# A weight stream with rows 5 KB apart in HBM and fewer blocks under way at its end

**Trace summary.** One profiled execution on the slowest core, in us unless ns is written; L12 is line 12 of the kernel. 1 busy time (PEld: TensorE's weight loads), 2 busy tenths in 40 slices (PEclk: granted clock), 3 DMA queues, 4 the chain that ended last, 5 costly groups with the idle time before them and its releaser, 6 DMA issues.

```text
span 499.1 us, 7229 instructions; the slowest of 8 cores (497.0 to 499.1 us)
## 1 busy us (share of the span) xinstructions
PE 460.5 (92%) x3034; PEld 275.9 (55%) x3034; DVE 146.2 (29%) x231; ACT 147.2 (29%) x245; POOL 18.7 (4%) x19
## 2 busy tenths in 40 slices
PE   1999999999999997999999979999998999998764
PEld 0857572663556554766665628888887333332222
DVE  2546505933331245342221471000100111020012
ACT  4544627413322152332221252423324000011013
POOL 5000000090000000000000000000000000000000
PEclk9999999999999998999999999999999999999998
DMA  8999999999999999999999999999999999999981
GB/s 232 343 331 324 318 338 327 329 327 337 326 317 344 327 326 331 324 339 323 337 315 336 325 332 328 330 334 313 340 331 337 317 342 327 322 336 341 321 299 61
DMA packets 44647, 159.59 MB, mean 320 GB/s; under 512 B 5268, under 2 KB 5526, under 8 KB 44616
## 3 DMA queue, kind: packets, MB, share of 16 engines
q1 hardware_dynamic: 44456, 158.86, 97.0%
q10 hardware_dynamic: 160, 0.28, 0.1%
HBM read 158.58 MB, written 0.54 MB: 319 GB/s over the span
## 4 chain that ended last, share of the span: by engine, by line
PE 76%; DMA 12%; DVE 6%; ACT 3%; issue 2%; SPq 0%; DVEq 0%; ACTq 0%
PE bank L818 28%; PE bank L808 12%; PE bank L809 11%; DMA raw<-in_w_stream 11%; PE bank L810 11%; PE bank L944 6%; PE bank L888 2%; PE bank L978 2%; DMA cols_sb<-in_cols 1%; ACT k_swap L1219 1%; DVE slot L1319 1%; PE bank L951 1%; DVE slot L1313 1%; ACT slot L1126 1%; PE bank L1015 1%
## 5 line engine op out<-in xcount | busy, mean ns | idle before, releaser
L818 PE MATMUL bank<-raw,h 128*64 128x512 f32 x256 | 118.8, 603 | 0.8 <-ACT t_ga L1173 0.8
L819 PE MATMUL bank<-raw,h 128*64 128x512 f32 x256 | 118.8, 603 | 0.0
L818 PEld LDWEIGHTS bank<-raw,h 128*64 128x64 f32 x256 | 32.4, 138 | 60.5 <-issue 58.8
L808 PE MATMUL bank<-slot,slot 128*128 128x512 f32 x128 | 52.4, 409 | 13.0 <-DVE slot L1319 13.0
L809 PE MATMUL bank<-slot,slot 128*128 128x512 f32 x128 | 50.5, 395 | 0.0
L1313 DVE SCALAR_TENSOR_TENSOR slot<-raw,cols_sb,slot 128x512 fp32r<-128x512 f32 x48 | 34.8, 767 | 53.1 <-ACT slot L1121 53.1
L810 PE MATMUL bank<-slot,slot 128*128 128x512 f32 x128 | 50.3, 393 | 0.0
L1319 DVE TENSOR_TENSOR slot<-raw,slot 128x1024 fp32r<-128x1024 f32 x24 | 30.7, 1279 | 60.2 <-ACT slot L1126 59.7
L1121 ACT ACTIVATE slot<-raw,cols_sb 128x512 fp32r<-128x512 f32 x48 | 32.0, 715 | 53.0 <-PE bank L810 46.9
L818 PE MATMUL bank<-raw,x_f 128*64 128x256 f32 (+1 forms) x96 | 33.2, 463 | 10.7 <-DMA raw<-in_w_stream 10.5
L808 PEld LDWEIGHTS bank<-slot,slot 128*128 128x128 f32 x128 | 24.4, 191 | 29.2 <-issue 22.8
(11 more groups left out here) (166 smaller groups left out, 601.6 us busy)
## 6 DMA issues: line engine op xcount, KB each, us to landing
raw<-in_w_stream SPq DMA_DIRECT2D x292, 512.0 KB, 19.0
raw<-in_x_t SPq DMA_DIRECT2D x8, 512.0 KB, 15.0
x_row<-in_x_tok SPq DMA_DIRECT2D x1, 512.0 KB, 6.5
turn_sb<-in_c_turn SPq DMA_DIRECT2D x2, 128.0 KB, 16.0
table<-bias_row SPq DMA_DIRECT2D x8, 32.0 KB, 12.3
out<-ple SPq DMA_DIRECT2D x1, 256.0 KB, 2.4
out<-ple ACTq DMA_DIRECT2D x1, 256.0 KB, 2.9
onehot<-in_c_onehot SPq DMA_DIRECT2D x1, 66.0 KB
```

The source lines that it names most:

```text
L808: pe.matmul(acc, st_hi, mv_hi, start=first, stop=False)
L818: pe.matmul(acc[0:OWN, :], st, left, start=first, stop=last)
L819: return pe.matmul(acc[OWN:P, :], st, right, start=first, stop=last)
```

**Old kernel.**

| | before |
|---|---|
| median of 3 runs | 497.54 us |
| span of the profiled execution, slowest core | 499.1 us |
| spans of the 8 cores | 497.0 to 499.1 us |
| granted TensorE clock, die 0 and die 1 | 0.993 and 0.996 |
| TensorE busy (matmul) | 460.5 us, 92% |
| VectorE, ScalarE busy | 146.2 us, 147.2 us |
| weight transfers, from issue to landing | 19.0 us median, 292 of 512 KB |
| moved in all | 159.59 MB, mean 320 GB/s |
| first and last issue of a weight transfer from 400 us on | 398.5 and 473.2 us |

**Task.**

```python
h = rms_norm(x, g_mix)                        # x: (512, 2048)
q_a, k_a, v_a, z_a, q_b, k_b, v_b, z_b, g_a, g_b = split(h @ w_in)
y_a = moba_attention(q_a, k_a, v_a, rel_bias) * silu(z_a)
y_b = retention(q_b, k_b, v_b) * silu(z_b)
merged = sigmoid(g_a) * (y_a @ w_a) + sigmoid(g_b) * (y_b @ w_b)
x = x + merged @ w_out
x = x + sigmoid(rms_norm(x, g_ple) @ w_ple_gate) * (p @ w_ple_proj)
out = rms_norm(x, g_final)
```

**Change tried.** The host puts 1 KB of zeros behind each row of a weight or x block, so that the rows lie 5 KB apart (640 KB a block); the transfer reads the same 4 KB of each row. For the last 48 of the 300 blocks SyncE also waits, ahead of issuing a block, until the block issued `most` places earlier has landed. So at most 8 blocks are under way for blocks 48 to 37 from the end, then 7 (36 to 27), 6 (26 to 17), 5 (16 to 9) and 4 (the last 8). The order, the slots and the arithmetic are the same.

```diff
+FREE_WORDS = 256
...
+ON_THE_WAY = (8, 4), (16, 5), (26, 6), (36, 7), (48, 8)
...
+QUEUED = [e[1] for e in QUEUE if e[0] in BLOCKS]
+
+def on_the_way(n):
+
+    for last, most in ON_THE_WAY:
+        if len(QUEUED) - n <= last:
+            return most
+    return None
...
+            sent = 0
             for e in QUEUE:
                 kind = e[0]
                 if kind in BLOCKS:
                     s = e[1]
                     slot_empty(LANDS[s][1])
+                    most = on_the_way(sent)
+                    if most is not None:
+                        raw_wait(sp, QUEUED[sent - most])
+                    sent += 1
                     if kind == "xT":
                         src = x_t[e[2]]
                     else:
                         src = w_stream[W_OF[(kind,) + e[2:]]]
                     semaphore, _ = landing(s)
-                    sp.dma_start(raw_of(s), src).then_inc(semaphore, 16)
+                    sp.dma_start(raw_of(s), src[:, 0:STEP]).then_inc(semaphore, 16)
...
+def spaced(blocks):
+
+    return np.concatenate([blocks, np.zeros(blocks.shape[:2] + (FREE_WORDS,), np.float32)], axis=2)
...
-        "w_stream": stream_blocks(given["w_in"][0], ...),
-        "x_t": np.ascontiguousarray(x.T.reshape(KT // 2, 2, P, S).transpose(0, 2, 1, 3).reshape(KT // 2, P, STEP)),
+        "w_stream": spaced(stream_blocks(given["w_in"][0], ...)),
+        "x_t": spaced(x.T.reshape(KT // 2, 2, P, S).transpose(0, 2, 1, 3).reshape(KT // 2, P, STEP)),
```

More of the change, by code:

```diff
@@ L1592 @@
     shared = {
-        "w_stream": stream_blocks(given["w_in"][0], given["w_a"][0], given["w_b"][0], given["w_out"][0],
-                                  given["w_ple_gate"][0], given["w_ple_proj"][0]),
-        "x_t": np.ascontiguousarray(x.T.reshape(KT // 2, 2, P, S).transpose(0, 2, 1, 3).reshape(KT // 2, P, STEP)),
+        "w_stream": spaced(stream_blocks(given["w_in"][0], given["w_a"][0], given["w_b"][0], given["w_out"][0],
+                                         given["w_ple_gate"][0], given["w_ple_proj"][0])),
+        "x_t": spaced(x.T.reshape(KT // 2, 2, P, S).transpose(0, 2, 1, 3).reshape(KT // 2, P, STEP)),
         "g_final": np.ascontiguousarray(given["g_final"].reshape(2, 4, 2, P).transpose(2, 0, 1, 3).reshape(2, STEP)),
```

**Forecast.** The prediction took the weight stream to bound the kernel, all 16 DMA engines being busy at 330 to 335 GB/s. It summed 497.5 - 2 (waits) - 2.5 (pitch) = 493.0 us, with a range of 485.0 to 498.5 us.

**After the run.** New time over old: 1.0043, so close to no change.

The kernel with the change takes 499.65 us (median of 6 runs, 499.17 to 500.63), the kernel before 497.56 us (6 runs beside them, 497.28 to 498.49). The ratio is 1.0043, with a 95% interval of 1.0031 to 1.0055: slower by 0.43%, where 0.9% faster had been forecast.

The account below looks back on a forecast made before the run.

Parts of the forecast that it names:

- 2 us gained by the waits: End of the weight stream: a limit of 4 blocks under way recovers 2 us of the 5.4 us of missing engine shares.
- 2.5 us gained by the pitch: Whole stream: 5 KB pitch raises the rate; 1% would be 4.9 us, partly lost where TensorE is busy, so 2.5 us.
- the other side: Whole stream: rows 5 KB apart read 1% slower, 502.5 us less 2 us from the end, 500.5 us; slower 0.13.
- The ragged end: Engines finish unevenly, share falling from 0.91 at 482 us to 0.02; missing shares up to 491.1 us total 5.4 us.
- an early engine still lead by some 6 us: Stream's end: 4 blocks at 1.57 us each leave an early engine that lead, about the raggedness already there.
- the late engines would get the rate that the early ones leave: Stream's end: if engines share one limit, holding early ones back gives late ones that rate; behind the 2 us.
- the waits would cost nothing: Stream's end: late engines never run dry with 4 blocks queued, so the waits themselves cost nothing.

**Why the prediction was wrong.**

The prediction was 493.0 us, from 2 us gained by the waits and 2.5 us gained by the pitch; the kernel took 499.65 us, 2.1 us more than before. With the wider rows alone it was 0.93% slower, with the added waits alone 0.2% faster, with both 0.43% slower.

**The main cause is the row pitch, and the step that failed is what it acts on.** The prediction took the pitch as something that acts on the rate of the stream, put a gain of 2.5 us on it though nothing in the profile priced it, and named as the other side a rate lower by 1%. With the 5 KB rows and without the added waits the kernel took 505.91 us against 501.11 us (ratio 1.0093, 1.0070 to 1.0116), and on a second chip the mean span of a core became longer by 3.5 us. The rate was nearly the same: 329.0 GB/s a core from 100 to 400 us against 329.0 and 329.6 in two traces with rows 4 KB apart, which leaves about 1 us at most to it. What changed is how evenly the 16 DMA engines move along. Each block lands in 16 parts: from the first to the last part of a 512 KB block 7.4 us passed with rows 4 KB apart and 10.8 us with rows 5 KB apart (blocks landing from 300 to 400 us, same chip). All engines are busy until 480 us either way (a DMA share of 1.00 to 1.01), so the share and the mean rate hardly show it; but a block counts as landed only with its last part. As a mean over the 8 cores the first part of the last block landed at 484.4 us instead of 483.1 us, and its last part at 493.9 us instead of 489.9 us. On the slowest core the DMA share was 0.06 to 0.07 from 490 to 496 us: one engine of sixteen was still at work, and its part landed 7.2 us after the fifteenth. With the blocks 640 KB apart, but the rows of each 4 KB apart, the spans were those of before (494.67 us against 495.00 us in the mean, on the second chip). So it is the distance of the rows inside a block. Packets and bytes are the same in number with both distances. Why the wider one makes some engines lag, in HBM or on the way, no run here shows.

The Trainium skill, in "DMA: Bandwidth & Descriptors", section "Latency and other measured facts", advises for row pitches at large powers of two to pad them by a few KiB "or lay tiles out contiguously". The layout before already was the second of these, rows one behind the other. In these runs padding it brought no rate: 329.0 GB/s against 329.6 on one chip.

**The ragged end was read rightly, and what the waits can do for it was put too high.** The prediction saw that the engines' shares fade over some 9 us at the end and that these gaps add up to 5.4 us of the whole set, and counted on 2 us from holding the early engines back. The waits without the wider rows gave 0.2% (500.24 us against 501.11 us, ratio 0.9968 to 0.9991), 0.9 us. It wasn't that the limit held too little: where the prediction let an early engine still lead by some 6 us, the parts of a late block landed within 2.1 us instead of 7.5. But this came mainly from delaying the early engines (first part of the last block 4.8 us later, last part 0.5 us earlier). What failed is that the late engines would get the rate that the early ones leave, and that the waits would cost nothing: from 460 to 480 us a core moved 315 GB/s at a share of 0.99, against 336 at 1.00 without them (means of 8 cores). Why the engines at work did not move more there stays open.

**The two parts don't add up either.** On the second chip the waits took back 2.3 us of the 3.5 us that the pitch had added to the mean span of a core (498.47 to 496.18 us; before 495.00 us), where without the pitch they took off 0.5 us (497.97 to 497.44 us, first chip). That engines further apart leave them more to gather fits this, but isn't shown by itself. Yet the kernel's time is that of the slowest core, and with both parts in place the two cores of a pair (0 and 1, 2 and 3, and so on) ended 3.0 us apart on average, against 0.8 us before, 1.7 us with the pitch alone and, on another chip, 0.8 us with the waits alone. So the later core of a pair is 2.3 us above before: 1.2 us of it is the higher mean and 1.1 us half of the wider distance. With the waits the time exceeds the longest span by 0.15 us less than without them, so 2.1 us are left, as much as the measured loss. In one execution one core moved 313 GB/s from 400 to 460 us and its neighbour 335; the neighbour was done by 484 us, and only then did the first reach 380:

```profile
400.00:460.00 60.00, 59.28 (x282) 20.53 (x280) 6.51 (x11) 4.18 (x8) 0.00 (x0) 1.00 0.98 313
...
480.00:484.00 4.00, 3.24 (x26) 1.51 (x24) 2.07 (x3) 0.91 (x3) 0.00 (x0) 1.00 0.96 343
484.00:488.00 4.00, 3.18 (x26) 1.49 (x24) 1.27 (x3) 0.98 (x3) 0.00 (x0) 1.00 0.95 380
```

These are core 4's rows of the table by stage after the change (the last two columns are the DMA share and GB/s); core 5's for the same stretches are

```profile
400.00:460.00 60.00, 60.00 (x304) 22.09 (x300) 6.52 (x11) 4.18 (x8) 0.00 (x0) 1.00 1.00 335
...
480.00:484.00 4.00, 3.73 (x22) 2.49 (x20) 1.27 (x3) 0.98 (x3) 0.00 (x0) 0.60 0.80 285
484.00:488.00 4.00, 2.58 (x23) 1.77 (x19) 1.51 (x5) 1.96 (x3) 0.00 (x0) 0.98 0.00 0
```

The Trainium skill, in "HBM Reference", section "Specifications (TRN2)", says that the two cores of a domain share its bandwidth and that a core alone moves more than its share. The last stretch agrees: 380 GB/s beside a neighbour at 0. From 400 to 460 us the neighbour gained little: 335 GB/s, where the cores before the change moved 330 on average, while the other fell to 313. So the distance arises because one core of the pair bears most of the loss; that the other takes its rate away isn't shown. Which core of a pair is held back was not settled: of the seven traced pairs that ended 2.9 us or more apart, it was in six the one whose engines lay further apart from 300 to 400 us; in the seventh, with the second largest distance of all (4.4 us), the two were nearly alike (11.6 and 11.9 us) and it was the other.

**The other side was named, for another reason.** A time of 500.5 us was given for the case that rows 5 KB apart are read at a rate lower by 1%. The measured 499.65 us came near it by luck: the rate from 100 to 400 us was lower by 0.2% or less, the waits gave 0.9 us and not 2, and the loss came through uneven engines and uneven pairs.

**What to carry to other kernels.**

A DMA share of 1 and an unchanged GB/s don't show that a stream is as good as before: look at how far apart the parts of one transfer land, and at the share of the engines in the last 10 us, because the last engine sets the landing. Don't book a gain for a new memory layout that no row prices; time the layout alone first. A limit on the transfers under way can gather the engines at the end, but in these runs it paid with rate while it did (315 GB/s against 336), and on cores that share memory it has to be judged by the later core and not by the mean.

**What the runs showed of the hardware.**

- The 16 parts of a 512 KB transfer land further and further apart as a long stream goes on: 3.9 us from 20 to 100 us, 5.9 us from 100 to 200 us and 7.4 us from 300 to 400 us with rows 4 KB apart, 4.3, 6.9 and 10.8 us with rows 5 KB apart (medians, mean of 8 cores of one chip).
- Chips differ by more than the change is worth: cores of the kernel before took 497.97 us on one chip and 495.00 us on another, on average over their full-clock pairs.
- One engine alone moved 27 GB/s, by the rows with a share of 0.06 to 0.07; in a full stream of 330 GB/s each of the 16 moves 21. So an engine that has fallen behind gains less than a third in speed when the others are done.
- With rows 5 KB apart the last part of the last block came over 3 us behind the fifteenth on 8 of 16 traced cores, with rows 4 KB apart (and blocks one behind the other) on none of 16, both without the added waits.
